# Input transposes by tile, row spreads in four places, and six fill matmuls

## The diff under test

- The x tiles are loaded and normalised in the order 0, 1, 2. TensorE transposes all 16 slices of tile 0, then all of tile 1, then picks the core's own rows; the 16 meta rows are transposed in the second step of the main loop and scaled by VectorE in one go.
- ScalarE evicts all slices of tile 0, and the even ones of tile 1; VectorE the odd ones of tile 1. The main loop's first step waits for tile 0 alone.
- Two of the nine row spreads stay in the front; three are in the main loop (steps 2, 4 and 6), two in the output projection, two in the expert stage, after the tenth gather. Those two read 8 rows that are loaded only then.
- The slots of the three x tiles are released one by one.
- 6 fill matmuls instead of 10.
- ScalarE does one square root on a constant at its start.

The core of the diff:

```diff
-WARM_MATMULS = 10
+WARM_MATMULS = 6
...
+SPREAD_ORDER = (2, 3, 0, 1, 4, 5, 6, 7, 8)
+EARLY_CHUNKS, LATE_CHUNKS = 7, 2
+ROW_PARTS, LATE_PARTS = J * EARLY_CHUNKS, J * LATE_CHUNKS
+LATE_ROWS_FROM = 8
...
-X_ORDER = (2, 0, 1)
+X_ORDER = (0, 1, 2)
...
                 if kind == "x":
-                    eng.wait_ge(hT_odd, KT // 2)
+                    eng.wait_ge(*((own_picked, 1), (hT_odd, KT // 2), (meta_turned, 1))[k])
...
-        assert len(spread_banks) == len(SPREADS)
+        spread_banks = (3, 3, 0, 1, 3, 4, 5, 3, 2)
...
+            sp.dma_start(ln2_chunks[0:LATE_PARTS - 1, :], ln2_in[0:LATE_PARTS - 1, :]).then_inc(ln2_loaded, 16)
+            sp.wait_ge(ln2_loaded, 16)
+            sp.dma_start(ln2_chunks[LATE_PARTS - 1:LATE_PARTS, :], ln2_in[LATE_PARTS - 1:LATE_PARTS, :]
+                         ).then_inc(ln2_loaded, 16)
...
             pe.wait_ge(early_loaded, 16)
             pe.wait_ge(rows_loaded, 16)
             pe.wait_ge(blocks_made, 1)
-            for n in range(len(SPREADS)):
+            for n in SPREAD_ORDER[:2]:
                 spread_rows(n)
+            def turn_x(t, k, o):
+                n = KEY_TILES[t][1]
+                return nc.tensor.transpose(o, slot("x", t)[0:n, k * P:(k + 1) * P], ident[0:n, 0:n])
             pe.wait_ge(x_normed_act, 1)
+            for k in range(KT):
+                if k >= 4:
+                    pe.wait_ge(hT_first, k - 3)
+                turn_x(0, k, ps[4 + k % 4][:, 0:P]).then_inc(h_turned, 1)
+            pe.wait_ge(x_normed_dve, 1)
+            for k in range(KT):
+                if k < 4:
+                    pe.wait_ge(hT_first, KT - 3 + k)
+                else:
+                    pe.wait_ge(hT_even if k % 2 == 0 else hT_odd, (k - 4) // 2 + 1)
+                turn_x(1, k, ps[4 + k % 4][:, P:2 * P]).then_inc(h_turned, 1)
             for j in range(J):
                 last = mm(ps[3][rows_of(j), :], ident[:, PREV:PREV + T], slot("x", 0)[:, j * W:(j + 1) * W],
                           start=True, stop=True)
             last.then_inc(own_picked, 1)
-            pe.wait_ge(x_normed_dve, 2)
-            pe.wait_ge(rows_copied, 7)
-            for k in range(KT):
-                if k >= 4:
-                    pe.wait_ge(hT_even if k % 2 == 0 else hT_odd, (k - 4) // 2 + 1)
-                for t, (lo, n) in enumerate(KEY_TILES):
-                    last = nc.tensor.transpose(ps[4 + k % 4][:, lo:lo + n], slot("x", t)[0:n, k * P:(k + 1) * P],
-                                               ident[0:n, 0:n])
-                last.then_inc(h_turned, 1)
             def conv_inputs(k):
-                pe.wait_ge(hT_even if k % 2 == 0 else hT_odd, k // 2 + 1)
                 wait_landed(pe, "ch", k)
                 for which in range(2):
                     for g in range(2):
...
-            pe.wait_ge(rows_copied, len(SPREADS))
+            pe.wait_ge(hT_first, KT)
+            wait_rows(pe, SPREAD_ORDER[1])
             for i in range(KT // 2):
                 conv_inputs(2 * i)
                 conv_inputs(2 * i + 1)
@@ -443,9 +474,25 @@
                     pe.wait_ge(hT_even, KT // 2)
                     pe.wait_ge(hT_odd, KT // 2)
+                elif i == 1:
+                    pe.wait_ge(x_normed_dve, 2)
+                    pe.wait_ge(own_copied, 1)
+                    for k in range(KT):
+                        last = turn_x(2, k, ps[3][:, k * META:(k + 1) * META])
+                    last.then_inc(meta_turned, 1)
+                elif i in (2, 4, 6):
+                    if i == 2:
+                        pe.wait_ge(hT_meta, 1)
+                    else:
+                        wait_rows(pe, SPREAD_ORDER[i // 2])
+                    spread_rows(SPREAD_ORDER[1 + i // 2])
                 latent(2 * i)
                 latent(2 * i + 1)
                 if i % 2 == 1:
+                    if i == 1:
+                        pe.wait_ge(hT_meta, 1)
...
             for n in range(4, CT):
+                if n < 6:
+                    spread_rows(SPREAD_ORDER[1 + n])
                 project(n)
...
                 last.then_inc(used["v"], 1)
+                if g == LATE_ROWS_FROM + 1:
+                    pe.wait_ge(ln2_loaded, 2 * 16)
+                    pe.wait_ge(ln2_blocks_made, 1)
+                    for n in SPREAD_ORDER[EARLY_CHUNKS:]:
+                        spread_rows(n)
                 if g == LATE[0] - 1:
+                    wait_rows(pe, SPREAD_ORDER[-1])
                     for n in range(WARM_MATMULS):
                         mm(ps[2][:, 0:HALF_W], ident, h1_alpha[:, 0:HALF_W], start=True, stop=True)
...
-            for n, (t, copies) in enumerate(zip(X_ORDER, (range(0, 5), range(5, 7), range(7, 9)))):
-                deviation(n + 1, t, KEY_TILES[t][1])
-                if t == 0:
-                    act.wait_ge(ln0_scaled, 1)
-                    nc.scalar.activation(slot("x", 0), slot("x", 0), ACT.Identity, scale=ln0_scale[:, 0, 0:1],
-                                         bias=ln0_scale[:, 0, 1:2]).then_inc(x_normed_act, 1)
-                for c in copies:
-                    copy_rows(c)
+            nc.scalar.activation(std[:, 3:4], eps[:, :], ACT.Sqrt)
+            deviation(1, 0)
+            act.wait_ge(ln0_scaled, 1)
+            nc.scalar.activation(slot("x", 0), slot("x", 0), ACT.Identity, scale=ln0_scale[:, 0, 0:1],
+                                 bias=ln0_scale[:, 0, 1:2]).then_inc(x_normed_act, 1)
+            deviation(2, 1)
             act.wait_ge(early_loaded, 16)
             g0, b0 = EARLY.cut(early, "ln0_gT"), EARLY.cut(early, "ln0_bT")
+            for k in range(KT):
+                act.wait_ge(h_turned, k + 1)
+                nc.scalar.activation(hT[:, k, 0:P], ps[4 + k % 4][:, 0:P], ACT.Identity, scale=g0[:, k:k + 1],
+                                     bias=b0[:, k:k + 1]).then_inc(hT_first, 1)
             for k in range(0, KT, 2):
-                act.wait_ge(h_turned, k + 1)
-                nc.scalar.activation(hT[:, k, :], ps[4 + k % 4][:, 0:L], ACT.Identity, scale=g0[:, k:k + 1],
+                act.wait_ge(h_turned, KT + k + 1)
+                nc.scalar.activation(hT[:, k, P:2 * P], ps[4 + k % 4][:, P:2 * P], ACT.Identity, scale=g0[:, k:k + 1],
                                      bias=b0[:, k:k + 1]).then_inc(hT_even, 1)
+            deviation(3, 2, META)
+            for n in range(5):
+                copy_rows(n)
             def mean_square(src, dim, col, done, parts=P):
                 nc.scalar.activation(square[0:parts, 0:src.shape[-1]], src, ACT.Square, scale=float(dim) ** -0.5,
                                      accum_out=mean_sq[0:parts, col:col + 1]).then_inc(done, 1)
...
-            row_stats(2)
-            row_scale(2)
-            row_stats(0)
-            row_scale(0)
-            row_stats(1)
-            row_scale(1)
+            for t in X_ORDER:
+                row_stats(t)
+                if t < 2:
+                    row_scale(t)
...
             for k in range(1, KT, 2):
-                dve.wait_ge(h_turned, k + 1)
-                nc.vector.tensor_scalar(hT[:, k, :], ps[4 + k % 4][:, 0:L], g0[:, k:k + 1], b0[:, k:k + 1],
+                dve.wait_ge(h_turned, KT + k + 1)
+                nc.vector.tensor_scalar(hT[:, k, P:2 * P], ps[4 + k % 4][:, P:2 * P], g0[:, k:k + 1], b0[:, k:k + 1],
                                         ALU.mult, ALU.add).then_inc(hT_odd, 1)
+            row_scale(2)
             dve.wait_ge(own_picked, 1)
-            dve.wait_ge(rows_copied, len(SPREADS))
-            link(nc.vector.tensor_tensor(own_h[:, :], ps[3][:, :], ROWS.cut(rows_sb, "ln0_g"), ALU.mult))
+            nc.vector.tensor_copy(own_h[:, :], ps[3][:, :]).then_inc(own_copied, 1)
+            dve.wait_ge(meta_turned, 1)
+            meta_cols, per_slice = hT[:, :, 2 * P:L], [P, KT, META]
+            link(nc.vector.tensor_tensor(meta_cols, ps[3][:, 0:KT * META].rearrange("p (k n) -> p k n", k=KT),
+                                         g0.unsqueeze(2).to_broadcast(per_slice), ALU.mult))
+            nc.vector.tensor_tensor(meta_cols, meta_cols, b0.unsqueeze(2).to_broadcast(per_slice), ALU.add
+                                    ).then_inc(hT_meta, 1)
+            dve.wait_ge(own_copied, 1)
+            wait_rows(dve, 1)
+            link(nc.vector.tensor_tensor(own_h[:, :], own_h[:, :], ROWS.cut(rows_sb, "ln0_g"), ALU.mult))
             link(nc.vector.tensor_tensor(own_h[:, :], own_h[:, :], ROWS.cut(rows_sb, "ln0_b"), ALU.add))
```

More of the change, by code:

```diff
@@ L92 @@
 SPREADS = [(lo, min(512, ROWS.width - lo)) for lo in range(0, ROWS.width, 512)]
-ROW_PARTS = J * len(SPREADS)
+SPREAD_ORDER = (2, 3, 0, 1, 4, 5, 6, 7, 8)
+EARLY_CHUNKS, LATE_CHUNKS = 7, 2
+ROW_PARTS, LATE_PARTS = J * EARLY_CHUNKS, J * LATE_CHUNKS
+LATE_ROWS_FROM = 8
 def order_of_tokens(core):
@@ L136, with build @@
 PLACE = {item: n for n, item in enumerate(STREAM)}
-def build(nc, x_all, early_in, rows_in, middle_in, weights, peer_uv, out):
```

(62 more changed lines are left out.)

## The program it belongs to

```python
h = layer_norm(concat([meta, x]), ln0_g, ln0_b)              # 16 + 256 tokens, 2048 wide
c_q, c_kv, k_rope, b_gate, c_gate, h_conv = split(h @ w_in)
o_attn = mla_attention(c_q, c_kv, k_rope, ...)               # chunk-causal, 8 heads
o_conv = short_conv(b_gate, c_gate, h_conv, conv_w)          # causal, width 3
mixed = concat([rms_norm(o_attn, attn_out_g), rms_norm(o_conv, conv_out_g)]) @ w_o
h = layer_norm(alpha * h + mixed, ln1_g, ln1_b)
idx, gate = top16_of_product_keys(h @ w_query, sub_keys)     # 8 heads x 16 of 16384 experts
w = softmax(gate) * gelu(einsum('thkd,td->thk', expert_u[idx], h))
h = layer_norm(alpha * h + einsum('thk,thkd->td', w, expert_v[idx]), ln2_g, ln2_b)
```

## The kernel as it stood

| | before |
|---|---|
| median of 3 runs | 436.58 us (435.78 to 453.24) |
| the profiled execution's own time | 437.29 us |
| its span on the slowest core, on all cores | 435.5 us, 431.3 to 435.5 us |
| TensorE matmul busy (PE) | 266.5 us, 61% |
| VectorE (DVE), ScalarE (ACT), GpSimd (POOL) busy | 138.9, 51.2, 34.3 us |
| moved by DMA | 143.50 MB, mean 330 GB/s |
| mean granted TensorE clock, by core | 0.716 to 0.731 of full speed |
| row spreads on TensorE (18 instructions) | 15.3 us |
| transposes of x (48 instructions) | 13.4 us |

### Profiler output for the unedited kernel

The page is one execution under the profiler, slowest core; times in us unless marked ns, Lnnn a source line. Parts: engine busy times, 40 slices in busy tenths (PEclk is TensorE's granted clock), DMA queues, the critical chain, the costliest instruction groups (busy, mean ns, idle before and its releaser), DMA issues.

```text
span 435.5 us, 4060 instructions; the slowest of 8 cores (431.3 to 435.5 us)
## 1 busy us (share of the span) xinstructions
PE 266.5 (61%) x1720; PEld 115.6 (27%) x1720; DVE 138.9 (32%) x264; ACT 51.2 (12%) x134; POOL 34.3 (8%) x40
## 2 busy tenths in 40 slices
PE   3999999999788899765852406333233323332265
PEld 1344444444245554131320201111011100111033
DVE  4523000000732300030360398234432443334453
ACT  1531000000403200000100021000000000000001
POOL 1000000000000000000032004111111011113000
PEclk9999999999969658966675658555555555555558
DMA  8999999999999999999999999999999999999980
GB/s 234 329 336 349 335 345 340 331 340 343 344 339 335 334 344 330 345 347 342 348 330 329 345 348 348 334 348 351 342 348 342 348 342 339 346 351 343 342 287 32
DMA packets 16225, 143.50 MB, mean 330 GB/s; under 512 B 1820, under 2 KB 2204, under 8 KB 4032
## 3 DMA queue, kind: packets, MB, share of 16 engines
q1 hardware_dynamic: 10832, 75.77, 51.2%
q0 software_dynamic: 5040, 67.11, 44.5%
q10 hardware_dynamic: 336, 0.37, 0.4%
HBM read 142.99 MB, written 0.26 MB: 329 GB/s over the span
## 4 chain that ended last, share of the span: by engine, by line
DMA 45%; PE 39%; DVE 9%; SPq 4%; ACT 1%; issue 1%; DVEq 0%; ACTq 0%
DMA ring<-in_peer_uv,rows 31%; DMA ring<-in_w_pq 10%; PE psum L416 7%; PE psum L408 7%; SPq L324 4%; PE psum L375 4%; DMA ring<-in_w_wo 3%; DVE ring L1126 3%; PE psum L398 3%; PE psum L575 3%; PE psum L693 2%; PE psum L459 2%; PE psum L433 2%; PE psum L699 1%; DMA square<-in_rows 1%
## 5 line engine op out<-in xcount | busy, mean ns | idle before, releaser
L693 PE MATMUL psum<-ring,hT 128*32 128x256 f32 x496 | 56.5, 602 | 117.9 <-ACT hT L830 117.9
L1126 DVE SCALAR_TENSOR_TENSOR ring<-ring,psum 128x2048 f32<-128x2048 f32 x32 | 72.9, 2287 | 94.7 <-DMA ring<-in_peer_uv,rows 92.6
L693 PEld LDWEIGHTS psum<-ring,hT 128*32 128x32 f32 x496 | 17.7, 152 | 156.3 <-ACT hT L830 142.8
L338 POOL DMA_INDIRECT ring<-in_peer_uv,rows x30 | 28.2, 942 | 346.4 <-DVE rows L1105 218.8
L642 PE MATMUL psum<-ring,qpT 128*32 128x256 f32 x256 | 25.4, 545 | 24.0 <-DMA ring<-in_w_pq 23.4
L416 PE MATMUL psum<-ring,hT 128*128 128x512 f32 x64 | 34.9, 626 | 0.0
L408 PE MATMUL psum<-ring,hT 128*64 128x512 f32 x128 | 30.2, 615 | 0.0
L826 ACT ACTIVATE acted<-dot 128x1 f32<-128x1 f32 x32 | 6.5, 203 | 153.3 <-DVE ring L1126 153.3
L969 DVE COPY qp<-psum 128x512 f32<-128x512 f32 x1 | 0.7, 694 | 70.2 <-PE psum L433 70.2
L375 PE MATMUL psum<-square,ckv 36*128 36x512 f32 (+1 forms) x18 | 15.3, 1044 | 7.3 <-DMA square<-in_rows 7.3
L642 PEld LDWEIGHTS psum<-ring,qpT 128*32 128x32 f32 x256 | 9.3, 144 | 39.0 <-DMA ring<-in_w_pq 31.1
(11 more groups left out here) (200 smaller groups left out, 245.1 us busy)
## 6 DMA issues: line engine op xcount, KB each, us to landing
ring<-in_w_ch SPq DMA_DIRECT2D x16, 1024.0 KB, 22.9
ring<-in_w_wo SPq DMA_DIRECT2D x16, 1024.0 KB, 26.8
ring<-in_w_pq SPq DMA_DIRECT2D x16, 1024.0 KB, 32.2
ring<-in_w_b SPq DMA_DIRECT2D x8, 1024.0 KB, 20.6
ring<-in_w_kvq SPq DMA_DIRECT2D x8, 960.0 KB, 20.7
ring<-in_w_uq SPq DMA_DIRECT2D x3, 768.0 KB, 17.1
ring<-in_x_all SPq DMA_DIRECT2D x2, 1024.0 KB, 8.7
ring<-in_w_uk SPq DMA_DIRECT2D x2, 1024.0 KB, 14.6
```

The source lines that it names most:

```text
L338: pool.indirect_dma_start(o, None, table, bass.IndirectOffsetOnAxis(ap=index, axis=0)).then_inc(done, 16)
L693: last = mm(ps[h][rows_of(j), 0:HALF_W], mixing[:, g, :], v_part(g)[:, j, h], start=False, stop=False)
L1126: nc.vector.scalar_tensor_tensor(out=slot("u", g), in0=slot("u", g), scalar=1.0, in1=h1_rows, op0=ALU.mult, op1=ALU.mult, accum_out=dot[:, ...
```

## Timing with the edit

The kernel now needs 1.0% more time.

| | before | after |
|---|---|---|
| median, all executions in the comparison | 443.36 us (435.78 to 453.24, 6 runs) | 442.43 us (437.25 to 443.5, 6 runs) |
| ratio after / before, undisturbed executions | | 1.0104, 95% interval 1.0073 to 1.0135 |
| span of the profiled execution's cores | 431.3 to 435.5 us | 431.7 to 441.5 us |
| mean granted TensorE clock, by core | 0.716 to 0.731 | 0.666 to 0.714 |
| matmul busy time of the slowest core | 266.5 us | 281.5 us |

The ratio says that the changed kernel is slower by 1.0%; it leaves out executions in which the cores of one die were held back against the other's, three of the kernel before (450 to 453 us) and one of the changed kernel (443.5 us). Over all six executions of each the two don't differ by much: the medians are 443.36 and 442.43 us, the means 445.6 and 441.7 us.

A forecast was written before the change was run, and what follows sets the result against it. Transfers were taken to bound the kernel, so only the tail could gain: about 1.9 us less 0.3, with a little noise, 436.6 - 1.6 = 435.0 us, between 433.3 and 437.2.

The forecast's parts named there:

- earlier main loop: Main loop: it can begin some ten microseconds sooner, but then waits for its weights, so no gain.
- strongest case for a slower kernel: Tail: six fills too few, clock rises later, 32 passes run slower; 2 us lost, 1.3 won, time 437.3 us.
- reasoning about the ring: Front: 15 slots held about 14.5 MB of loads, refilled before these ran out; no DMA time lost, none to win.
- Seven spreads: Seven of nine row spreads leave the front; those in output projection and expert stage fall into transfer waits, costing nothing.
- The tail: Fills ahead of the last products are on the path; fewer gain about 1.9 us, less 0.3 for the last column.

## Review

### Why the prediction was wrong

**The main cause.** In the changed kernel TensorE is granted a clock of 0.81 on one or two pairs of neighbouring cores, from about 5 us after the main loop's start to its end, in five of six executions. On such a core the loop took 90.5 us instead of 75.8 us on a core at 1.00, the ring slots came free too late, the DMA engines stood idle for 9.3 us, and the core ended 8.1 us later. The kernel's time is its slowest core's. The one execution without such a pair took 437.25 us, against 441.1 to 443.5 us of the five. With an idle stretch of about 12 us put ahead of the transposes, and nothing else changed, the clock stayed up in the loop in eight of ten executions, which took 436.0 to 437.7 us; the other two took 454 us. On a different chip six more matmuls in the place of the idle stretch, with the loop at the same time within 4 us, brought the fall in all five executions and 452.9 us, while an idle stretch right ahead of the loop had it in one of six.

**How much slower the change is.** Less than the ratio of 1.0104 says. It sets four executions with such a pair and one without against three of the kernel before at 435.8 to 436.7 us, while three more of the kernel before took 450 to 453 us. The medians over all executions are 443.36 us before and 442.43 us after. That the changed front brings the fall more often is shown by a later comparison on one chip: the changed kernel with 10 fill matmuls had it in four of four executions (444.2 us), and the kernel before in 2 of 17 (436.6 us).

**The step that failed.** The prediction said that an earlier main loop only waits for its weights, so that work in the front could neither win nor lose. It took the loop's rate for granted, at the granted clock of 1.00 that every core showed through the loop in the profiled execution before. None of its sums had a term for another clock, and its strongest case for a slower kernel was 2 us in the tail. On core 3 the loop starts 11.4 us earlier than on the slowest core before but at 0.81 it ends 6.6 us later, and then the same reasoning about the ring works the other way: transfers do bound the kernel only as long as TensorE gives slots back in time.

**Where it was right.** On cores that keep their clock the change wins and loses next to nothing: 433.5 us in the mean against 433.0 us, with a DMA share of 0.99 to 1.02 on core 4 in every window between 26 and 200 us. Seven spreads and the earlier start are worth nothing there, as forecast, since the transfers were without a gap before. Only the place was wrong: the loop doesn't wait for its weights on core 4 (TensorE is busy in 75.5 of the 76 us from 26 to 102 us) and ends 7.7 us earlier than before; transfers come into its chain only behind the loop, with 18.9 us for an output projection weight from 162.7 us on.

**The tail.** This is the term of the sum that was too large. Four fill matmuls less were to give 1.6 us. In the kernel before, with this alone changed, the ratio was 0.9982 (0.9965 to 0.9999), 0.8 us, and from the start of the fills to the last product the profiles show 0.15 us in the mean of eight cores. The six fills did end early, in 3.5 us on core 7, where the forecast had 4.5. But the products behind them don't then start back to back: they began 1.25 and 1.12 us after one another instead of 0.89 and 0.43. In the changed kernel the same groups began 1.61 and 1.15 us apart on core 3, and its tail was as long with 10 fills as with 6 (8.16 and 8.17 us). The forecast also took one core's tail, core 7's, whose 8.40 us is the longest of the eight.

**What brings the lower clock, and what stays open.** It isn't that less TensorE work stands in the front, or that spreads stand in the loop: six spreads more in the front left the fall in every execution, and the clock falls at 31.7 to 32.1 us, ahead of the first meta transpose (39.3 us) and spread in the loop. It isn't the start of the loop in time, nor a step from idle to dense work: an idle stretch right ahead of the loop gave one such execution in six. An idle stretch makes it rare, ahead of the transposes or behind them. But the kernel before has no idle stretch in its front and shows it seldom on two of the three chips of the experiments (2 of 17 and 1 of 13 executions, 4 of 9 on the third). What sets its front apart is that the loop begins below its full rate: the first 16 matmuls took 4.6 to 6.0 us on seven of eight cores, at different moments on each, where the changed kernel has 3.65 us on all eight. (The eighth, core 1, took 3.65 us before too, and kept 1.00.) Transposes made one at a time brought such a start back (4.1 to 5.1 us on the eight cores) and no such clock in four executions, but on a chip without a run of the changed kernel beside it. This points to dense transposes that run into the loop at the full rate on all cores at once. But that isn't enough by itself: behind the idle stretch ahead of the transposes, transposes and loop follow in the same way, with 3.65 us on all eight cores, and eight of ten executions kept the clock. What fits all the runs is two things together, a loop that begins at the full rate on all cores and TensorE work ahead of it without an idle stretch of some 10 us. That is read out of the runs afterwards, over several chips, and no run tested it; the cause of the fall stays open.

The Trainium skill, "TensorE: Matmul & The Clock Gate", section "Part 1: The HAM clock gate", describes a peak-current limiter that takes a whole die to 13/16 of its clock, 0.8125, once three of its cores run dense matmuls. The trace agrees on the value, 0.81. It differs on the rest: here pairs of cores fall and the other pair of the die can keep 1.00 through the loop, and in the profiled execution of the kernel before all eight cores ran the loop, 71.5 to 73.8 us, at 1.00.

### What to carry to other kernels

A forecast that a part is bound by transfers holds only while TensorE keeps the clock that the profile showed. When a change makes TensorE's work ahead of a long loop denser, look at the granted clock of every core in the loop, not at the slowest core's page alone, and over several executions. An engine that does nothing can be worth something: here 12 us of idling ahead of the transposes made the median 437.6 us, where the same front without them, with 10 fills, took 444.2 us on the same chip. But two of those ten executions took 454 us, so by the mean the gain is half of that (440.5 against 443.8 us). Fill matmuls ahead of the last products also keep these products back to back, so their cost is less than their length: in the kernel before, six fills took 2.1 us less than ten, and the tail was 0.15 us shorter.

### What the hardware showed that was not expected

- The views give a granted clock of 1.00 from the span's start, and yet the first matmuls ran at about half rate: in the kernel before the eight own-row picks took 1.93 us, and 1.06 us on some cores of the changed kernel; the first 16 matmuls of the loop 4.63 us on core 7, and later groups of 16 took 3.65 us. The trace's first entry for the clock comes only at 27.0 to 43.3 us in the kernel before (39.7 us on core 7, 2 us into its loop). In the front, durations tell the clock, not the record.
- A lower clock on a core costs nothing until the ring's slack is used up: on core 3 the DMA share was 0.98 or more from 32 to 115 us, at a clock of 0.81. In the kernel before, executions with such a pair took 445 to 453 us, and with the loop started 11 us earlier 441 to 445 us: the change makes the fall frequent and at the same time cheaper.
- Behind six fills the last two product groups began 1.12 to 1.18 us apart on all eight cores, in the kernel before and in the changed one. The profile names transfers as what they waited for, but core 7 of the kernel before with 6 fills had a DMA share of 0.06 from 426 to 427 us. What the gap is was not tried.
